# One block of own scores per head for both directions, and narrow products for the second level

### What is the reference?

```python
def _chunk_scan(q, logf, k, v):
    ...
        bcum = jnp.cumsum(lfc, axis=2)
        diff = bcum[:, :, :, None, :] - bcum[:, :, None, :, :]
        decay = jnp.exp(jnp.where(causal[:, :, None], diff, -jnp.inf))
        scores = jnp.einsum("bgtk,bgtsk,bgsk->bgts", qc, decay, kc)
        o = o_inter + jnp.einsum("bgts,bgsv->bgtv", scores, vc)
    ...

def hgrn2_mixer(h, w_in, lb, gn_g, w_out):
    q, z_f, z_b, v, g = jnp.split(h @ w_in, 5, axis=-1)
    ...
    logf = jnp.logaddexp(jnp.log(lb_h), jnp.log1p(-lb_h) + jax.nn.log_sigmoid(z2))
    k2 = (1 - lb_h) * jax.nn.sigmoid(-z2)
    out = _chunk_scan(q2, logf, k2, v2)
    ...
    o = out[:, :, 0] + out[:, ::-1, 1]
    o = o * lax.rsqrt(jnp.mean(o * o, axis=-1, keepdims=True) + EPS)
    ...
    return o @ w_out
```

### Which lines change?

The diagonal part is made once per head instead of once per unit: `add_keys` adds the keys of the two directions on VectorE, and one product with the queries follows. Both directions' picks go into the same A, which is multiplied with the values once per head. So a head has 15 events in place of 16, and one `pv_own` in place of two. Level 64 is now one product of 64 keys by 64 queries per tile (all 128 channels are still summed over), taken by a plain copy of 64 partitions; level 32 is two products of 32 keys by 32 queries per tile (eight per unit), taken by two plain copies of 32 partitions. The masked picks of the levels 16 to 1 read and write only the query columns of the wanted halves, 256 of the 512. The buffer R shares the place of SQ to make room for the added keys. The diff, cut to its core (what it leaves out are new counts of semaphores, and waits that go with them):

```diff
+                self.SQ, self.KK, self.T, self.G1, self.G2 = view(50.5, (S,)), view(52.5, (S,)), view(54.5, (S,)), view(56.5, (S,)), view(76, (S,))
+                self.R = self.SQ
...
+            @staticmethod
+            def event(u, p):
+
+                return 15 * (u // 2) + 7 * (u % 2) + p
+
+            def add_keys(self, dve, h):
+
+                K = self.head(h)["K"]
+                dve.wait_ge(self.k_made.sem, self.k_made.at(2 * h + 2))
+                if h:
+                    dve.wait_ge(self.scored.sem, self.scored.at(self.event(2 * h - 2, 0) + 1))
+                nc.vector.tensor_tensor(self.KK, K[:, 0, :], K[:, 1, :], ALU.add).then_inc(self.k_added.sem, 1)
+
             def score_pe(self, pe, u, p):
 
-                e = 8 * u + p
+                e, d = self.event(u, p), u % 2
                 if e >= 2:
                     pe.wait_ge(self.picked.sem, self.picked.at(e - 1))
                 if p == 0:
-                    pe.wait_ge(self.k_made.sem, self.k_made.at(u + 1))
+                    pe.wait_ge(self.k_added.sem, self.k_added.at(u // 2 + 1))
                     pe.wait_ge(self.q_made.sem, self.q_made.at(u // 2 + 1))
+                    lhs, rhs = self.KK, self.head(u // 2)["Q"]
                 else:
                     g = len(LEVELS) * u + p - 1
                     pe.wait_ge(self.ready.sem, self.ready.at(g + 1))
-                b = self.head(u // 2)
+                    lhs = rhs = self.X[:, g % 2, :]
                 for j in range(NT):
                     c = slice(j * P, (j + 1) * P)
-                    lhs = self.X[:, g % 2, c] if p else b["K"][:, u % 2, c]
-                    rhs = self.X[:, g % 2, c] if p else b["Q"][:, c]
-                    last = nc.tensor.matmul(bank[4 + e % 2][:, c], lhs, rhs, start=True, stop=True)
+                    if p == 1:
+                        keys, queries = 64 * d, 64 - 64 * d
+                        last = nc.tensor.matmul(bank[4 + e % 2][keys:keys + 64, j * P + queries:j * P + queries + 64], lhs[:, j * P + keys:j * P + keys + 64],
+                                                rhs[:, j * P + queries:j * P + queries + 64], start=True, stop=True)
+                    elif p == 2:
+                        for b in range(2):
+                            keys, queries = j * P + 64 * b + 32 * d, j * P + 64 * b + 32 - 32 * d
+                            last = nc.tensor.matmul(bank[4 + e % 2][64 * b + 32 * d:64 * b + 32 * d + 32, queries:queries + 32], lhs[:, keys:keys + 32],
+                                                    rhs[:, queries:queries + 32], start=True, stop=True)
+                    else:
+                        last = nc.tensor.matmul(bank[4 + e % 2][:, c], lhs[:, c], rhs[:, c], start=True, stop=True)
                 last.then_inc(self.scored.sem, 1)
 
             def pick(self, dve, u, p):
-                e = 8 * u + p
+
+                e, d = self.event(u, p), u % 2
                 dve.wait_ge(self.scored.sem, self.scored.at(e + 1))
                 A3, b3 = self.rows(self.A, P), self.rows(bank[4 + e % 2][:], P)
                 if p == 0:
                     if u:
-                        dve.wait_ge(self.pv.sem, self.pv.at(2 * u))
+                        dve.wait_ge(self.pv.sem, self.pv.at(3 * (u // 2)))
                     nc.vector.tensor_tensor(A3, b3, ident.unsqueeze(1).to_broadcast([P, NT, P]), ALU.mult).then_inc(self.picked.sem, 1)
+                    return
+                dve.wait_ge(self.picked.sem, self.picked.at(e))
+                if p == 1:
+                    keys, queries = slice(64 * d, 64 * d + 64), slice(64 - 64 * d, 128 - 64 * d)
+                    nc.vector.tensor_copy(A3[keys, :, queries], b3[keys, :, queries]).then_inc(self.picked.sem, 1)
+                elif p == 2:
+                    for b in range(2):
+                        keys, queries = slice(64 * b + 32 * d, 64 * b + 32 * d + 32), slice(64 * b + 32 - 32 * d, 64 * b + 64 - 32 * d)
+                        last = nc.vector.tensor_copy(A3[keys, :, queries], b3[keys, :, queries])
+                    last.then_inc(self.picked.sem, 1)
                 else:
-                    dve.wait_ge(self.picked.sem, self.picked.at(e))
-                    nc.vector.copy_predicated(A3, MASKS[:, u % 2, p - 1, :].unsqueeze(1).to_broadcast([P, NT, P]), b3).then_inc(self.picked.sem, 1)
+                    m = LEVELS[p - 1]
+                    half = slice(m, 2 * m) if d == 0 else slice(0, m)
+                    A4, b4 = (a.rearrange("p (t b c) -> p t b c", t=NT, c=2 * m)[:, :, :, half] for a in (self.A, bank[4 + e % 2][:]))
+                    mask = MASKS[:, d, p - 1, :].rearrange("p (b c) -> p b c", c=2 * m)[:, :, half]
+                    nc.vector.copy_predicated(A4, mask.unsqueeze(1).to_broadcast([P, NT, P // (2 * m), m]), b4).then_inc(self.picked.sem, 1)
 
             def tokens_pe(self, pe, h):
                 pj, VF = self.projected[h], self.head(h)["VF"]
...
                 last.then_inc(self.pv.sem, 1)
 
-            def pv_own(self, pe, u):
-                h = u // 2
-                pe.wait_ge(self.picked.sem, self.picked.at(8 * u + 8))
-                for r in range(NT):
-                    last = nc.tensor.matmul(bank[6 + h % 2][:, self.tile(u, r)], self.VT[:, self.order(u, r), :], self.A[:, self.tile(u, r)],
-                                            start=False, stop=True, skip_group_check=True)
+            def pv_own(self, pe, h):
+
+                pe.wait_ge(self.picked.sem, self.picked.at(15 * h + 15))
+                for j in range(NT):
+                    c = slice(j * P, (j + 1) * P)
+                    last = nc.tensor.matmul(bank[6 + h % 2][:, c], self.VT[:, j, :], self.A[:, c], start=False, stop=True, skip_group_check=True)
                 last.then_inc(self.pv.sem, 1)
 
             def square_act(self, act, h):
-                act.wait_ge(self.pv.sem, self.pv.at(4 * h + 4))
+                act.wait_ge(self.pv.sem, self.pv.at(3 * h + 3))
                 if h:
-                    act.wait_ge(self.summed.sem, self.summed.at(h))
+                    act.wait_ge(self.applied.sem, self.applied.at(2 * h - 1))
                 nc.scalar.activation(self.SQ, bank[6 + h % 2][:], ACT.Square).then_inc(self.squared.sem, 1)
 
             def sum_pe(self, pe, h):
@@ -2058,8 +2101,6 @@
 
             def root_act(self, act, h):
                 act.wait_ge(self.summed.sem, self.summed.at(h + 1))
-                if h:
-                    act.wait_ge(self.applied.sem, self.applied.at(2 * h - 1))
...
                 h, d = u // 2, u % 2
                 if l == 0:
                     self.part(pe, 0)
-                    if u:
-                        H.pv_own(pe, u - 1)
-                    H.score_pe(pe, u, 0)
+                    if d == 0:
+                        if h:
+                            H.pv_own(pe, h - 1)
+                        H.score_pe(pe, u, 0)
                     H.score_pe(pe, u, 1)
                 elif l == 1:
                     self.part(pe, 0)
@@ -2198,11 +2240,13 @@
                     H.sub(dve, g + 1)
                 H.mult(dve, g)
                 if l == 0:
+                    if d == 0:
+                        H.add_keys(dve, h)
                     if u:
                         H.pick(dve, u - 1, len(LEVELS))
                     if u < 15:
                         H.scan(dve, u + 1)
-                elif l == 1:
+                elif l == 1 and d == 0:
                     H.pick(dve, u, 0)
                 if l:
                     H.pick(dve, u, l)
...
                 self.H = H
 
             def pe(self, pe):
-                self.H.pv_own(pe, 15)
+                self.H.pv_own(pe, 7)
                 self.H.sum_pe(pe, 7)
 
             def act(self, act):
```

More of the change, by code:

```diff
@@ L1780, in __init__ @@
                 self.diff, self.exped, self.ready = signal("level_diff").take(N), signal("level_exp").take(N), signal("level_ready").take(N)
-                self.scored, self.picked = signal("level_scored").take(8 * U), signal("level_picked").take(8 * U)
-                self.crossed, self.copied, self.pv = signal("cross_scored").take(2 * U), signal("cross_copied").take(2 * U), signal("pv_done").take(2 * U)
+                self.scored, self.picked = signal("level_scored").take(15 * 8), signal("level_picked").take(15 * 8)
+                self.crossed, self.copied, self.pv = signal("cross_scored").take(2 * U), signal("cross_copied").take(2 * U), signal("pv_done").take(3 * 8)
+                self.k_added = signal("keys_added").take(8)
                 self.scanned, self.chunk_diff, self.chunk_exp = signal("scanned").take(NT * U), signal("chunk_diff").take(U), signal("chunk_exp").take(3 * U)
@@ L1793, in __init__ @@
                 self.QS, self.KE, self.E2, self.AX, self.VT = view(38, (7, P)), view(41.5, (S,)), view(43.5, (S,)), view(45.5, (6 * P,)), view(48.5, (NT, P))
```

(10 more changed lines are left out.)

### Where does the old version spend its time?

The page is one execution under the profiler, slowest core; times in us unless marked ns, Lnnn a source line. Parts: engine busy times, 40 slices in busy tenths (PEclk is TensorE's granted clock), DMA queues, the critical chain, the costliest instruction groups (busy, mean ns, idle before and its releaser), DMA issues.

```text
span 2229.9 us, 26958 instructions
## 1 busy us (share of the span) xinstructions
PE 2108.7 (95%) x10048; PEld 1637.4 (73%) x10048; DVE 1484.1 (67%) x2641; ACT 917.9 (41%) x1737; POOL 15.5 (1%) x15
## 2 busy tenths in 40 slices
PE   4888999999998999999999999999999989999998
PEld 2665567777666776577888887788888777888886
DVE  6567775667365599977565555899999965343433
ACT  3344453344443342344233233665666634232231
POOL 1000000000000000000000000000000000000000
PEclk8999998999998999999999999999999999999999
DMA  8422222343223221134555551111111112232321
GB/s 327 170 97 73 88 71 71 132 143 114 95 92 105 68 67 48 38 133 151 180 191 177 186 187 61 57 58 50 55 49 56 48 50 82 86 104 95 94 95 57
DMA packets 65985, 228.77 MB, mean 103 GB/s; under 512 B 7105, under 2 KB 9281, under 8 KB 65729
## 3 DMA queue, kind: packets, MB, share of 16 engines
q1 hardware_dynamic: 65856, 227.05, 30.6%
HBM read 224.93 MB, written 2.10 MB: 102 GB/s over the span
## 4 chain that ended last, share of the span: by engine, by line
PE 78%; DVE 14%; ACT 4%; issue 3%; DMA 1%; SPq 0%; DVEq 0%; ACTq 0%
PE bank L377 20%; PE bank L379 20%; PE bank L378 20%; DVE arena L1737 6%; PE bank L1999 4%; PE bank L649 2%; PE bank L683 1%; PE bank L1188 1%; PE bank L1213 1%; DVE w_lo L315 1%; PE bank L2036 1%; PE bank L1202 1%; DVE arena L497 1%; ACT arena L1231 1%; PE bank L933 1%
## 5 line engine op out<-in xcount | busy, mean ns | idle before, releaser
L377 PE MATMUL bank<-h_hi,w_hi 128*128 128x512 f32 (+1 forms) x1616 | 666.0, 412 | 24.8 <-DVE h_lo L643 13.2
L379 PE MATMUL bank<-h_hi,w_lo 128*128 128x512 f32 (+1 forms) x1616 | 638.3, 395 | 0.0
L378 PE MATMUL bank<-h_lo,w_hi 128*128 128x512 f32 (+1 forms) x1616 | 636.1, 394 | 0.0
L306 ACT ACTIVATE w_hi<-w_raw 128x1024 fp32r<-128x1024 f32 (+3 forms) x293 | 290.9, 994 | 300.0 <-PE bank L379 289.5
L315 DVE TENSOR_TENSOR w_lo<-w_raw,w_hi 128x1024 fp32r<-128x1024 f32 (+3 forms) x290 | 332.8, 1149 | 88.4 <-ACT w_hi L306 88.0
L377 PEld LDWEIGHTS bank<-h_hi,w_hi 128*128 128x128 f32 (+1 forms) x1616 | 307.8, 190 | 99.6 <-issue 28.7
L379 PEld LDWEIGHTS bank<-h_hi,w_lo 128*128 128x128 f32 (+1 forms) x1616 | 306.5, 190 | 68.6
L378 PEld LDWEIGHTS bank<-h_lo,w_hi 128*128 128x128 f32 (+1 forms) x1616 | 308.0, 191 | 61.2 <-issue 4.1
L377 PE MATMUL bank<-a_hi_t,w_hi 128*128 128x512 f32 x512 | 203.0, 396 | 0.0
L378 PE MATMUL bank<-a_lo_t,w_hi 128*128 128x512 f32 x512 | 203.0, 396 | 0.0
L379 PE MATMUL bank<-a_hi_t,w_lo 128*128 128x512 f32 x512 | 202.9, 396 | 0.0
(11 more groups left out here) (254 smaller groups left out, 2475.0 us busy)
## 6 DMA issues: line engine op xcount, KB each, us to landing
w_raw<-weights_dram SPq DMA_DIRECT2D x261, 512.0 KB, 3.6
ada_raw<-ada_dram SPq DMA_DIRECT2D x128, 512.0 KB, 3.6
arena<-ada_dram SPq DMA_DIRECT2D x8, 1024.0 KB, 15.8
w_raw<-weights_dram SPq DMA_DIRECT2D x16, 256.0 KB, 2.6
xT<-x_dram SPq DMA_DIRECT2D x1, 2048.0 KB, 14.4
out_dram<-xT SPq DMA_DIRECT2D x8, 256.0 KB, 2.2
tables<-tables_dram SPq DMA_DIRECT2D x1, 1536.0 KB, 19.8
w_raw<-weights_dram SPq DMA_DIRECT2D x8, 144.0 KB, 3.5
```

The costliest lines, as they stand in the source:

```text
L306: nc.scalar.activation(WH[:, slot, 0:w], RAW[:, raw, 0:w], ACT.Copy).then_inc(w_hi_ready, 1)
L377: nc.tensor.matmul(o, WH[:, slot, cols], self.hi(k), start=(k == 0), stop=False)
L378: nc.tensor.matmul(o, WH[:, slot, cols], self.lo(k), start=False, stop=False)
L379: last = nc.tensor.matmul(o, WL[:, slot, cols], self.hi(k), start=False, stop=(k == self.K - 1))
```

### How long did it take before?

| | us |
|---|---|
| median of 3 executions | 2232.5 (2225.56 to 2234.05) |
| the profiled execution | 2231.72 |
| its span | 2229.9 |
| TensorE matmul busy in the span | 2108.7 (95%) |
| VectorE busy | 1484.1 (67%) |
| ScalarE busy | 917.9 (41%) |
| L1999, own scores, matmuls | 133.8 in 1024 records |
| L2012, the masked picks | 82.0 in 112 |
| L2009, the pick of the diagonal | 11.0 in 16 |
| L2044, own scores times values, matmuls | 17.0 in 128 |

### What was expected?

TensorE was taken to bound the seven woven heads, saving 3.1 us each (22 us), and VectorE the last head, saving 3; the 25 us, less 3 for moved waits, gave 2210 us, between 2200 and 2225.

### Did it help?

Change in run time: -0.41%.

| | before | after |
|---|---|---|
| median | 2232.43 us (20 runs) | 2224.39 us (20 runs) |
| ratio | | 0.9959 (95%: 0.9952 to 0.9967) |
| span of the profiled execution | 2229.9 us | 2221.5 us |
| one woven head | 50.58 us | 49.63 us |
| recurrence: first cross product to the sum of the last head | 1409.80 to 1810.63, 400.8 us | 1408.21 to 1801.52, 393.3 us |

The kernel became 8 us faster; 22 were forecast. The median lies 0.6 us inside the upper edge of the range, and the interval ends at 0.9952, above the 0.990 of the likeliest case: the change is within 0.5%, to which a chance of 0.15 was given. The recurrence accounts for 7.5 us. A woven head is one of the first seven, into whose work the projection of the next head is woven; 50.58 and 49.63 us are the distances between equal steps of two such heads.

A forecast was written before the change was run, and what follows sets the result against it.

The forecast's parts named there:

- the range: Whole kernel: forecast time between 2200 and 2225 us, with 2210 us as the predicted value.
- the likeliest case: Whole kernel: faster by over 0.5%, given a chance of 0.79, with 2210 us predicted.
- within 0.5%: Whole kernel: time changes by no more than 0.5% either way, given a chance of 0.15.
- TensorE sets the pace where the change acts: Woven head: TensorE busy for all 50.6 us, VectorE for 47.85, so time falls by what TensorE loses.
- TensorE loses 3.1 us a head: Woven heads: 1.8 us from dropped products, 0.9 at level 64, 0.5 at level 32; 22 us over seven heads.
- VectorE loses 4 us and stays about 3 us below TensorE: Woven heads: masked picks save 3.1 us, copies of levels 64 and 32 save 1 more; no new wait.
- The last head gives 3 us: Last head, without a projection to fill TensorE (busy 42.56 of 55 us): it follows VectorE and saves 3 us.
- The strongest way to the other side: Levels 64 and 32: small products don't overlap, some 0.2 us a record; kernel near 2260 us; slower had chance 0.06.
- the 3 us taken off: Whole kernel: 3 us off the 25 us gain for waits that move, such as the diagonal product awaiting added keys.

### Why was the prediction wrong?

**The main cause.** In each woven head (a head into whose work the projection of the next is woven) the change took about 2.6 us of products off TensorE, and the head got only 0.95 us shorter, because on one stretch VectorE took over as the limit. That stretch runs from the scaling of the last head's output, in the first direction, to the operands of level 16 of the second. In the kernel before, VectorE ended it only 0.51 us before TensorE started level 16. That was all it had to spare, although it was idle for 2.75 us of 50.6. In the changed kernel TensorE stands 1.05 us ahead of that product. With full products put back in the second direction, for the levels 64 and 32 just ahead of it, a head took 49.62 us against 49.63, so there TensorE's time no longer counts; the same put back in the first direction cost 0.36 us a head. And with all work kept, moving it shortened the head of the changed kernel: to 49.14 us with two VectorE operations put behind the stretch, to 48.98 with ScalarE's root and the scaling one slot later, to 48.85 with both.

Step by step:

1. *TensorE sets the pace where the change acts.* Right for the kernel before. With the narrow picks alone put into it, which took 2 us a head off VectorE and nothing off TensorE, a head took 50.54 us against 50.58. It stopped being right with the change.

2. *TensorE loses 3.1 us a head: 1.8 by the dropped diagonal product and product with the values, 0.9 at level 64, 0.5 at level 32.* Too much. The diagonal and the product with the values took 0.89 us each, as forecast. But level 64 was put 0.45 us cheaper per direction, and is cheaper by 0.08: from the projection product ahead of it to the second one behind it 1.27 us pass (1534.88 to 1536.15) where the full product of the kernel before took 1.35:

```profile
1543.31 0.39 PE L379 MATMUL bank<-h_hi,w_lo 128*128 128x512 f32 x1
1543.54 1.05 PE L1999 MATMUL bank<-arena 128*128 128x128 f32 x8
...
1544.66 0.39 PE L378 MATMUL bank<-h_lo,w_hi 128*128 128x512 f32 x1
```

   Level 32 takes 1.04 (1537.08 to 1538.12), so it saves 0.31, a little more than forecast. The two together give about 0.4 us per direction, and full products put back in the first direction cost 0.36. The sum is 1.8 + 0.8 = 2.6 us. I priced the products themselves and not the change from one width to another, which costs about 0.1 us ahead (0.32 from start to start in place of 0.23). TensorE's busy time in a head fell by only 2.1 us (50.60 to 48.49), as products that come behind a wait take longer.

3. *VectorE loses 4 us and stays about 3 us below TensorE, and no new wait forms.* This is the step that failed. (By its own terms the distance was 2.75 + 4.1 - 3.1, about 3.7 us.) VectorE lost 2.3 us. The masked picks of the levels 16, 8 and 4 took 0.43 us, as forecast from a 256-column operation, but those of the levels 2 and 1 took 0.73, as long as with 512 columns. Level 32 needs two copies, 0.63 us up to the next operation (1540.38 to 1541.01), as much as the one pick they replace (1545.25 to 1545.88 before). More than the size, the comparison was wrong: the difference of the busy times of a whole head, 2.75 us, was taken for headroom. Most of those gaps were waits that VectorE cannot pass: 1.35 us for a root that follows TensorE's sum, 0.82 for the diagonal product. The work between the scaling and level 16 fell by 1.5 us, but new waits of 0.91 us came up inside it, 0.72 of them for ScalarE's sigmoid, which the operations now taken away had covered.

   The account of 0.95 us: 0.58 came from VectorE's stretch (20.32 to 19.74), and 0.37 from the distance between its end and the start of level 16, which fell from 0.51 to the 0.14 that remains where TensorE waits for it. The rest of the loop, over TensorE's other products, the sum and the root, gave nothing; it took 29.75 us in both kernels. The 0.4 us that the narrow products of the first direction save there are lost again behind the waits: level 16 of the second direction takes 1.13 us and not 1.05, and level 8 comes 2.62 us after it and not 2.28, and takes 1.13 too.

4. *The last head gives 3 us.* It gave nothing: from the product with the values at its start to its last sum 45.42 us passed before, 45.36 after. VectorE was busy for 3 us less there (34.05 in 47 us against 37.01), but little of that reached its length: in the chain of waits over that stretch VectorE's part fell by 2.0 us (12.7 to 10.7), ScalarE's stayed at 9.5, and TensorE's rose by 4.2 (14.3 to 18.5). A part of that rise is the clock. Before level 16 of the first direction TensorE was idle in both kernels, and behind that idle time the granted clock fell to 0.50, the lower of its levels of 1.2 and 2.4 GHz. In the kernel before it fell when level 16 was done (0.50 from 1776 to 1778), in the changed kernel already ahead of it (0.50 from 1764 to 1770). Level 16, before and after:

```profile
1773.72 1.13 PE L1999 MATMUL bank<-arena 128*128 128x128 f32 x8 [3.68 <-DVE arena L1981]
...
1764.52 2.05 PE L2028 MATMUL bank<-arena 128*128 128x128 f32 x8 [4.33 <-DVE arena L1988]
```

   So level 16 took 2.05 us in place of 1.13, and the sum 1.72 in place of 1.39. Those 1.25 us are read from two profiles, and no run kept TensorE busy there. That the longer idle time moved the fall forward is not shown: with the sharing alone the idle time was 3.68 us, as before, and level 16 took 1.62.

   The Trainium skill says in "TensorE: Matmul & The Clock Gate", Part 1: The HAM clock gate, that an idle TensorE falls back to its 1.2 GHz. Both profiles agree, with the granted clock of 0.50 behind the idle time.

5. *The strongest way to the other side: small products take their whole latency, 16 records 3.2 us.* It did not happen. Sixteen records of 32 columns took 0.38 us, 0.024 each. The Trainium skill says in "TensorE: Matmul & The Clock Gate", section "LDWEIGHTS (loading the stationary operand)", that the time of a weight load goes with its columns and not with its rows; the traces agree, with 191 ns at 128 columns, 137 at 64 and 112 at 32, so that a fixed part stands on top, and for 32 columns with 112 ns at 128 rows and 106 at 32.

So the direction was right and the size was off by 14 us. By the terms of the prediction about 3.5 us of that lie in the price of the narrow products, 11.5 in VectorE's stretch in the seven woven heads, and 3 in the last head. On the other side 3 had been taken off for waits in advance, and about 1 us of gain came beyond 0.95 a head: 0.5 in the first head, and 0.3 in one that had taken 50.87 us before. That the median still lies 0.6 us below the forecast's upper edge of 2225 us is luck, as the steps 2 to 4 were all off; the 3 us taken off stood for a wait of the diagonal product, and not for the wait ahead of level 16 that came.

What stays open: with all waits moved a head took 48.85 us, where 2.6 us off TensorE's 50.6 would give 48.0. About 0.55 us of that is waiting still, before level 16 of the first direction; the rest was not taken apart. And what moved the fall of the clock in the last head was not tested.

### What carries over to other kernels?

When one engine is busy for all of a stretch and another for 95%, the second can be a limit too. Look in the timeline for the point where the busy engine takes up what the other has made, and measure how early it was ready: that distance (here 0.51 us, of which 0.14 pass in any case), and not the idle share, is what the busy engine can lose there before the other takes over. A cut of one engine may then pay only together with one of the other, on the same stretch of the loop. Here sharing the diagonal and the product with the values, alone, brought 0.22 us a head, the narrow picks alone 0.04, the two together 0.59, and the narrow products on top 0.95. And an operation that waits holds up everything behind it in its engine's queue. Moving only the scaling, which reads the root, one slot later left VectorE's wait at 1.55 us in place of 1.52 and the head at 49.57; moving the root on ScalarE with it brought the head to 48.98.

### What was not expected of the hardware?

- A masked copy of 256 columns took 0.43 us when the columns lie in runs of 4 or more, and 0.73 us in runs of 2 and 1 (levels 2 and 1), the time of the one over all 512 columns. The plain products of VectorE over half the columns (L1987) did not show this: 406 to 422 ns over all levels.
- Between projection products of 512 columns, eight records of 64 columns saved 0.08 us against eight of 128, and sixteen of 32 columns saved 0.31. Ahead of both, the weight load starts 0.36 us after the last one has ended and together with its own product (1535.20, 1537.40), where a load of 128 columns starts 0.23 us ahead of its product (1543.31, product at 1543.54):

```profile
1535.20 0.54 PEld L2020 LDWEIGHTS bank<-arena 128*64 128x64 f32 x8 [0.36 <-issue]
1535.81 0.19 PEld L377 LDWEIGHTS bank<-h_hi,w_hi 128*128 128x128 f32 x1
...
1537.40 0.33 PEld L2025 LDWEIGHTS bank<-arena 128*32 128x32 f32 x16 [0.36 <-issue]
```

- In the chain of waits a full event of own scores took 1.13 us when it had waited for its operands, and 0.89 when they were there.
